# Seven weight loads of a decoder-layer kernel split at partition 120

## The chip, the cores and the metric

The kernel runs on one core of one Trainium2 chip. The metric is the device time of one execution in microseconds (us); the figure for a kernel is the median over several executions. The core has the engines PE (matrix products), DVE (vector), ACT (scalar functions), POOL and SP, and 16 DMA engines that move data between the chip's main memory and the on-chip buffers of 128 partitions.

## The reference

One decoder layer over 512 tokens of width 1024, in float32. Three parts follow one another:

```python
mix = token_mixer(x, ...)                          # gated recurrence and short convolution, W_out
x = layer_norm(ALPHA * x + mix, ln1_g, ln1_b)
x = layer_norm(ALPHA * x + peer(x, pk_w_q, pk_sub_keys, pk_u, pk_v), ln2_g, ln2_b)
x = x + sigmoid(x @ ple_w_gate) * (p @ ple_w_proj)
```

`peer` is a retrieval from 16384 experts of one neuron each. For each token and each of 8 heads a query (`x @ w_q`) is scored against two sets of 128 keys, the best 16 pairs are chosen, and for each chosen expert one row of `pk_u` and one row of `pk_v` is fetched: `h = gelu(u . x)`, and the sum over `softmax weight * h * v` is the result. That is 128 expert rows for each of the 512 tokens.

## The kernel before

The 512 tokens are four blocks (0 to 3) of 128, one token to a partition. Block 0 is taken through the mixer, the first normalization and the query scores ahead of the others, so that its experts can be fetched while the mixer still works on blocks 1 to 3.

**The gathers.** An expert's `u` and `v` lie side by side in one array `pk_uv`. One gather (`indirect_dma_start`, line 711, on POOL's queue) fetches for each of the 128 tokens of a block the `u|v` row of one chosen expert: 128 rows of 8 KB, 1 MB. There are 512 such "rows" r, 128 to a block, and the whole program after the start of the retrieval is written as a loop over r. The buffers `uv` form a ring of six; a seventh joins for the rows 91 to 127, and two others from row `QUERY_R` on. POOL issues gather r when the buffer's previous row has been used up.

**What uses a row.** DVE forms the dot product `u . x` (`dot`, line 1482) once the row has landed, ACT makes the gelu, the coefficient and a diagonal matrix of it (lines 957, 961, 969), and PE adds `coefficient * v` into an accumulator by two products with that diagonal matrix (`sum_v`, line 1993). For 155 of the rows DVE does the last step instead (lines 1493, 1495).

**The work between the rows.** The functions `tail_row` of each engine place the rest of the mixer of blocks 1 to 3, their queries and searches, and the end of a finished block (`fin_*`, `x2_turn`, `gate_mm`, `proj_mm`) at given rows. The searches of block b+1 run during block b.

**The weight loads.** All of them are issued by SP, in the order of the program, each after a wait for the buffer to be free. The query weights of blocks 1 to 3 are eight loads of 1 MB (`query_fetch(h)`, line 635, through `fetch`, line 548) into two buffers in turn. They are read by `query` (PE, line 1960), which waits for them by `loaded` (line 423): a semaphore of the buffer and the number that it has when the load is complete, 16 for each load that the buffer has seen. `query_fetch(0)` and `query_fetch(1)` come first, then the projection weights `w_ple`, then the gate weights `w_gate` of the last stage (4 MB, line 657), then the queries 2 to 7 with small loads and stores between them. `w_gate` is read by PE in `gate_mm` (line 2043, first at the end of block 0) and by ACT in `gate_hi` (line 1013, near the end); both wait for `gate_in` at 16.

**The end.** After row 511, DVE adds the last row (`last_sum`, line 1549), PE turns the result and forms the gate product in three parts (line 2163), and SP stores block 3 in three pieces (line 676).

Of the kernel before, what the change touches and what calls it, by code (L numbers as in the profile page):

```python
# [20 lines left out]
P = 128  # L21
# [11 lines left out]
def build(nc, x, x_t, p_t, w_a, w_in, vec_cols, w_branch_a, w_branch_b, w_out,  # L33
# [6 lines left out]
    PKH = sub_keys_t.shape[1] // 2  # L40
# [14 lines left out]
    with ctx:  # L55
# [4 lines left out]
        def place(name, shape, dt, offset):  # L60
            return nc.alloc_sbuf_tensor_at(name, [P] + shape, dt, offset=offset)
# [29 lines left out]
        def slot(i):  # L91

            if i < 4:
                return raw[:, i]
            if i < 6:
                return raw_w[:, i - 4]
            return raw_y[:, i - 6] if i < 8 else raw_g[:, i - 8]
# [83 lines left out]
        w_gate = place("w_gate", [KT, D], F32, o_mix + 32 * K)  # L181
# [38 lines left out]
        def sem(name):  # L220
            return ctx.enter_context(nc.semaphore(name))
# [7 lines left out]
        raw_in = [sem(f"raw_in{i}") for i in range(12)]  # L229
# [36 lines left out]
        gate_in, ple_in, ln2_in, p_in = sem("gate_in"), sem("ple_in"), sem("ln2_in"), sem("p_in")  # L266
# [152 lines left out]
        LOADS += [(("out", c), (c + 2) % 3) for c in range(4)]  # L419
        LOADS += [(("query", 1, h), h % 2) for h in range(PKH)]  # L420
        SLOT = dict(LOADS)

        def loaded(*name):

            names = [n for n, slot in LOADS if slot == SLOT[name]]
            return raw_in[SLOT[name]], 16 * (names.index(name) + 1)

        def blocks(pc):
            return range(*PIECES[pc])
# [57 lines left out]
        def bank(r):  # L487
            return BANK[r]
# [29 lines left out]
        def chunk_end(m):  # L518

            if m < 8:  # L520
                return USE["merge", 1, m // 2, 2 * (m % 2) + 1] + 1
            return USE["out", 1, m - 8, TB - 1] + 1
# [3 lines left out]
        def _(sp):  # L526
# [21 lines left out]
            def fetch(src, *name):  # L548
                sp.dma_start(slot(SLOT[name]), src).then_inc(raw_in[SLOT[name]], 16)

# [84 lines left out]
            def query_fetch(h):  # L635
                if h < 2:
                    sp.wait_ge(t_done, chunk_end(9 + h))
                else:
                    sp.wait_ge(t_done, USE["query", 1, h - 2, 1] + 1)
                fetch(pk_w_q[h], "query", 1, h)  # L640

            ov = out.rearrange("a (b p) d -> p (a b) d", p=P)

# [4 lines left out]
            def load_p(b):  # L648
                sp.dma_start(pT[:], p_t[b]).then_inc(p_in, 16)

            query_fetch(0)
            query_fetch(1)
            sp.wait_ge(t_done, chunk_end(11))
            sp.dma_start(w_ple[:], ple_w_proj).then_inc(ple_in, 16)

            sp.wait_ge(x1_done, TB)
            sp.dma_start(w_gate[:], ple_w_gate).then_inc(gate_in, 16)
            query_fetch(2)
            query_fetch(3)
            load_p(0)  # L660
# [55 lines left out]
        def _(act):  # L716
# [90 lines left out]
            def zh(n):  # L807

                m, kq = divmod(n, ZQ)
                if kq == 0:  # L810
                    for i in range(2):
                        act.wait_ge(*loaded(*TILES[m], i))
                if n == 2:
                    act.wait_ge(unit_done, A_UNITS)
                if n >= 4:
                    act.wait_ge(*z_read(n - 4))
                if z_buf(n) == 4:
                    act.wait_ge(oT_done, HEADS)
                if z_buf(n) == 5:
                    act.wait_ge(t_done, USE["cbt", 1] + 1)  # L820
                nc.scalar.activation(zw_hi[z_buf(n)][:].rearrange("p k (a n) -> p a k n", a=2),
                                     z_raw(m)[:, :, 2 * kq:2 * kq + 2, :], ACT.Copy).then_inc(zh_done, 1)
# [185 lines left out]
            def gate_hi(k):  # L1008

                if k == 0:  # L1010
                    act.wait_ge(gate_in, 16)
                    act.wait_ge(tk, TK * (ITEMS - 1) + 10)
                nc.scalar.activation(wg_hi[:, k, :], w_gate[:, k, :], ACT.Copy,
                                     scale=vecs[:, GAIN + k:GAIN + k + 1]).then_inc(wh_done, 1)
# [25 lines left out]
            for r in range(ROWS):  # L1040
                row(r)
                if r % BLOCK_ROWS == BLOCK_ROWS - 1 and r < ROWS - 1:
                    x_current(r // BLOCK_ROWS + 1)
                for i, rows in SEARCH:
                    if r == rows[9] + (i > 1):
                        exps_of(i)
                tail_row(r)
                b, k = divmod(r - BLOCK_ROWS, BLOCK_ROWS)
                if b >= 0:
                    if k == 2:  # L1050
                        root_of(b, x2_var, x2_root)
                    if k == FIN_TURN + 1:
                        x2_turn_out(b)
                    if k == FIN_GATE[-1] + 1:
                        gate_tanh(b, 0)
                        gate_tanh(b, 1)
                if r in C_ROW and C_ROW.index(r) % KT == KT - 1:
                    c_copy(C_ROW.index(r) // KT)
                if r in HI_ROW:
                    gate_hi(HI_ROW.index(r))  # L1060
# [645 lines left out]
        def _(pe):  # L1706
# [139 lines left out]
            def pair0(r, name, lhs):  # L1846

                t_free(r)
                for i in range(2):
                    pe.wait_ge(*loaded(*name, i))  # L1850
                    for k in range(KT):
                        last = T.matmul(B[bank(r)][:, i * CW:(i + 1) * CW], lhs[:, k, 0:P], slot(SLOT[name + (i,)])[:, k, :],
                                        start=(k == 0 and i == 0), stop=(k == KT - 1), skip_group_check=True)
                last.then_inc(t_done, 1)
# [35 lines left out]
            def unit_mm(n, k):  # L1890
                r = USE["unit", n]
                if k == 0:
                    if n == 0:
                        pe.wait_ge(xT_in, 16)
                    pe.wait_ge(*loaded("unit", n // 2))
                    t_free(r)
                half = n % 2
                last = T.matmul(B[bank(r)][:, 0:SEQ - P], slot(SLOT["unit", n // 2])[:, k, half * P:half * P + P],  # L1898
                                xT[:, k, P:], start=(k == 0), stop=(k == KT - 1), skip_group_check=True)
                if k == KT - 1:  # L1900
                    last.then_inc(t_done, 1)

            def merge(pc, c, i, ks=range(KT)):
# [4 lines left out]
                ab, half = i // 2, i % 2  # L1908
                w = slot(SLOT["merge", 2 * c + ab])
                r = USE["merge", pc, c, i]  # L1910
# [126 lines left out]
            def gate_mm(b, n):  # L2037
                i, k = divmod(n, KT)
                if n == 0:
                    pe.wait_ge(x2T_done, 2 * b + 2)  # L2040
                    if b == 0:
                        pe.wait_ge(gate_in, 16)
                last = T.matmul(B[6 + i][:], x2T[:, k, :], w_gate[:, k, i * 512:(i + 1) * 512],  # L2043
                                start=(k == 0), stop=(k == KT - 1), skip_group_check=True)
                if k == KT - 1:
                    last.then_inc(g_mm, 1)
# [81 lines left out]
            for r in range(ROWS):  # L2128
                if r <= JOBS_FIRST:
                    tail_row(r)  # L2130
                    if r > 0 and r - 1 not in SHARED:
                        sum_v(r - 1)
                if JOBS_FIRST <= r < ROWS - 1 and r not in SHARED:
                    sum_v(r)
                if r in ACC_ROW:
                    add_acc(ACC_ROW.index(r))
                if r > JOBS_FIRST:
                    tail_row(r)
                b, k = divmod(r - BLOCK_ROWS, BLOCK_ROWS)
                if b >= 0:  # L2140
                    if k == FIN_TURN:
                        x2_turn(b)
                    if k in FIN_GATE:
                        gate_mm(b, FIN_GATE.index(k))
                    if k in FIN_P:
                        proj_mm(b, FIN_P.index(k))
                if r in C_ROW:
                    c_matmul(C_ROW.index(r))
                if r == ROWS - 8:
                    for n in range(4):  # L2150
                        proj_mm(TB - 1, n)
# [70 lines left out]
```

## Time and profile before

| | |
|---|---|
| median of 3 runs | 1784.13 us (1782.55 to 1785.39) |
| span of the profiled execution | 1781.0 us |
| median less span | 3.1 us |
| PE, DVE, ACT, POOL busy | 1576.0, 1318.9, 776.5, 494.9 us |
| bytes moved by DMA | 655.39 MB, of which 536.90 MB by the 512 gathers |
| gathers issued from, to | 342.7 us to 1746.0 us |

The span runs from the first to the last instruction of the profiled execution. What lies around it is not told for that execution; against the median it is 3.1 us. An "idle before" names what ended the wait of an engine. The DMA share of a stretch is the mean busy share of the 16 DMA engines, so one engine that works alone is 1/16, or 0.06; since the packets of one engine overlap a little, 1.01 is a stretch in which none of the 16 rests.

### The profile page before, as it was taken

How to read it: one execution, taken by the hardware profiler on the slowest of the kernel's cores; microseconds unless marked ns; L12 is line 12 of the kernel's file. 1: busy time of each engine (PE TensorE's matmuls, PEld its weight loads, DVE VectorE, ACT ScalarE, POOL GpSimd, SP SyncE). 2: the span in 40 equal slices, each digit the busy share in tenths (PEclk: the TensorE clock that was granted, in tenths of full speed). 3: DMA queues.
4: the chain of work that ended last, by engine and by line, in shares of the span. 5: the costliest groups of instructions: out<-in, count | busy, mean ns of one | idle time of the engine just before them, and what ended most of it. 6: DMA issues, size and time to landing. Idle time of an engine off the chain costs nothing. (4 is left out here: it accounts for less than half of the span.)

```text
span 1781.0 us, 16986 instructions
## 1 busy us (share of the span) xinstructions
PE 1576.0 (88%) x5000; PEld 875.8 (49%) x5000; DVE 1318.9 (74%) x2797; ACT 776.5 (44%) x1933; POOL 494.9 (28%) x528
## 2 busy tenths in 40 slices
PE   8999999999999997989788667788898878787778
PEld 7888888866555575544344222333333323222224
DVE  4454588589988999678878886876666687766666
ACT  6666695322222225343334434444444443444453
POOL 0000000122222232323333443333333333333331
PEclk9999999999999999999899899999999999999999
DMA  5113289799999999999999999999999999999994
GB/s 213 66 66 141 98 321 398 275 422 421 407 421 421 421 415 398 424 413 418 417 410 421 421 422 421 421 422 421 421 422 421 421 401 423 421 421 421 422 420 173
DMA packets 94933, 655.39 MB, mean 368 GB/s; under 512 B 10368, under 2 KB 14208, under 8 KB 17152
## 3 DMA queue, kind: packets, MB, share of 16 engines
q0 software_dynamic: 73728, 536.90, 72.7%
q1 hardware_dynamic: 20832, 116.96, 16.8%
q8 instruction: 37, 0.61, 0.1%
q10 hardware_dynamic: 288, 0.52, 0.1%
q14 instruction: 48, 0.39, 0.1%
HBM read 652.25 MB, written 2.10 MB: 367 GB/s over the span
## 5 line engine op out<-in xcount | busy, mean ns | idle before, releaser
L1993 PE MATMUL psum<-uv,diag 128*128 128x512 f32 x1424 | 711.1, 629 | 190.3 <-ACT diag L969 186.9
L1482 DVE CUSTOM_DVE_ANT_0 uv<-uv,psum 128x1024 f32<-128x1024 f32 x512 | 623.2, 1218 | 297.1 <-DMA uv<-in_pk_uv,idx 291.2
L711 POOL DMA_INDIRECT uv<-in_pk_uv,idx x512 | 492.5, 962 | 1251.3 <-PE psum L1993 566.5
L1993 PEld LDWEIGHTS psum<-uv,diag 128*128 128x128 f32 x1424 | 257.9, 195 | 612.4 <-ACT diag L969 392.9
L957 ACT ACTIVATE gelu<-dots 128x1 f32<-128x1 f32 x512 | 103.5, 202 | 782.0 <-DVE dots L1482 779.6
L1898 PE MATMUL psum<-xT,raw 128*128 128x384 f32 x640 | 208.7, 487 | 0.8 <-DMA raw<-in_w_in 0.8
L1495 DVE SCALAR_TENSOR_TENSOR oT<-uv,coef,oT 128x1024 f32<-128x1024 f32 x151 | 193.3, 1280 | 3.3 <-ACT coef L961 3.3
L1898 PEld LDWEIGHTS psum<-xT,raw 128*128 128x128 f32 x640 | 121.0, 191 | 82.5 <-DMA raw<-in_w_in 1.4
L961 ACT ACTIVATE coef<-gelu,weight 128x1 f32<-128x1 f32 x512 | 150.9, 295 | 16.7
L969 ACT ACTIVATE diag<-ident,coef 128x128 f32<-128x128 f32 x356 | 143.0, 402 | 11.6
L1734 PE MATMUL psum<-xTh,w_hi 128*128 128x512 f32 x248 | 98.7, 398 | 0.0
L1734 PE MATMUL psum<-xTl,w_hi 128*128 128x512 f32 x248 | 96.9, 391 | 0.0
L1734 PE MATMUL psum<-xTh,w_lo 128*128 128x512 f32 x248 | 96.7, 390 | 0.0
L1960 PE MATMUL psum<-oT,raw 128*128 128x384 f32 x256 | 91.5, 488 | 0.0
L1096 DVE TENSOR_TENSOR w_lo<-raw_a,w_hi 128x1024 fp32r<-128x1024 f32 x32 | 39.2, 1225 | 69.3 <-ACT w_hi L726 69.0
L1960 PEld LDWEIGHTS psum<-oT,raw 128*128 128x128 f32 x256 | 49.0, 192 | 45.5 <-issue 25.5
L1734 PEld LDWEIGHTS psum<-xTl,w_hi 128*128 128x128 f32 x248 | 46.6, 188 | 10.0
L1734 PEld LDWEIGHTS psum<-xTh,w_lo 128*128 128x128 f32 x248 | 46.7, 188 | 9.1
L1734 PEld LDWEIGHTS psum<-xTh,w_hi 128*128 128x128 f32 x248 | 46.7, 188 | 8.9
L2043 PE MATMUL psum<-w_gate,x2T 128*128 128x512 f32 x96 | 47.9, 593 | 0.0
L726 ACT ACTIVATE w_hi<-raw_a 128x1024 fp32r<-128x1024 f32 x32 | 34.0, 1061 | 31.4 <-PE psum L1734 27.9
L957 ACT ACT_TABLE_LOAD x35 | 44.9, 1283 | 0.6
(248 smaller groups left out, 1723.0 us busy)
## 6 DMA issues: line engine op xcount, KB each, us to landing
raw<-in_w_in SPq DMA_DIRECT2D x32, 1024.0 KB, 9.0
raw_a<-in_w_a SPq DMA_DIRECT2D x12, 1024.0 KB, 4.7
raw<-in_pk_w_q SPq DMA_DIRECT2D x10, 1024.0 KB, 9.0
raw_y<-in_w_in SPq DMA_DIRECT2D x8, 1024.0 KB, 6.7
raw<-in_w_branch_a SPq DMA_DIRECT2D x8, 1024.0 KB, 8.6
uv<-in_pk_uv,idx POOLq DMA_INDIRECT x512, 14.6
raw<-in_w_out SPq DMA_DIRECT2D x6, 1024.0 KB, 9.2
raw_w<-in_pk_w_q SPq DMA_DIRECT2D x6, 1024.0 KB, 6.7
```

The source lines that it names most:

```text
L711: pool.indirect_dma_start(row_uv(r)[:], None, pk_uv, bass.IndirectOffsetOnAxis(idx[:, i % 2, j:j + 1], 0)).then_inc(row_loaded(r)[0], 16)
L957: nc.scalar.activation(gelu[:, r % 4:r % 4 + 1], dots[:, r % 32:r % 32 + 1], ACT.Gelu).then_inc(gelu_done, 1)
L961: nc.scalar.activation(coef[:, r % 8:r % 8 + 1], gelu[:, r % 4:r % 4 + 1], ACT.Copy, scale=weight[:, i % 2, j:j + 1]).then_inc(coef_done, 1)
L969: nc.scalar.activation(diag[:, n % DR, :], ident[:], ACT.Copy, scale=coef[:, r % 8:r % 8 + 1]).then_inc(diag_done, 1)
L1096: V.tensor_tensor(w_lo[:, s], raw_a[:, slot, half], w_hi[:, s].bitcast(F32), ALU.subtract).then_inc(lo_done, 1)
L1482: V.tensor_tensor_reduce(u, u, x_cur[:], 1.0, 0.0, ALU.mult, ALU.add, dots[:, r % 32:r % 32 + 1]).then_inc(dot_done, 1)
L1495: V.scalar_tensor_tensor(out=acc, in0=v, scalar=c, in1=acc, op0=ALU.mult, op1=ALU.add).then_inc(acc_step, 1)
L1734: last = T.matmul(B[bk][:], w[:, s, k, :], xx[:, k, :], start=(k == 0 and i == 0), stop=(k == KT - 1 and i == 2))
L1898: last = T.matmul(B[bank(r)][:, 0:SEQ - P], slot(SLOT["unit", n // 2])[:, k, half * P:half * P + P], xT[:, k, P:], start=(k == 0), stop=(k ...
L1960: last = T.matmul(B[bank(r)][:, 0:n], w[:, k, a * P:a * P + P], turned[:, k, :], start=(k == 0), stop=(k == KT - 1), skip_group_check=True)
L1993: last = T.matmul(B[i][:], diag[:, n % DR, :], row_uv(r)[:, D + i * 512:D + (i + 1) * 512], start=(r in FIRST), stop=last_of_block, skip_g ...
L2043: last = T.matmul(B[6 + i][:], x2T[:, k, :], w_gate[:, k, i * 512:(i + 1) * 512], start=(k == 0), stop=(k == KT - 1), skip_group_check=True)
```

## The change

Seven loads become two transfers each: the gate weights, and the query weights 2 to 7 of blocks 1 to 3. The first transfer of each carries the partitions 0 to 119, the second the partitions 120 to 127. Both transfers add 16 to the same semaphore, so a split load counts 32: `loaded` sums 32 for a split load and 16 for any other, and the two waits for `gate_in` ask for 32.

```diff
         SLOT = dict(LOADS)
+        IN_TWO = [("query", 1, h) for h in range(2, PKH)]
+        TWO = (slice(0, 120), slice(120, P))
...
             names = [n for n, slot in LOADS if slot == SLOT[name]]
-            return raw_in[SLOT[name]], 16 * (names.index(name) + 1)
+            return raw_in[SLOT[name]], sum(32 if n in IN_TWO else 16 for n in names[:names.index(name) + 1])
...
                     sp.wait_ge(t_done, USE["query", 1, h - 2, 1] + 1)
-                fetch(pk_w_q[h], "query", 1, h)
+                if ("query", 1, h) in IN_TWO:
+                    for part in TWO:
+                        s = SLOT["query", 1, h]
+                        sp.dma_start(slot(s)[part], pk_w_q[h][part]).then_inc(raw_in[s], 16)
+                else:
+                    fetch(pk_w_q[h], "query", 1, h)
...
             sp.wait_ge(x1_done, TB)
-            sp.dma_start(w_gate[:], ple_w_gate).then_inc(gate_in, 16)
+            for part in TWO:
+                sp.dma_start(w_gate[part], ple_w_gate[part]).then_inc(gate_in, 16)
...
-                    act.wait_ge(gate_in, 16)
+                    act.wait_ge(gate_in, 32)
...
-                        pe.wait_ge(gate_in, 16)
+                        pe.wait_ge(gate_in, 32)
```

The program's order on PE, DVE, ACT and POOL stays as it was. On SP the place of the seven loads reads as follows before the change (`raw` is the buffer of the query weights, `pT` the last stage's input of a block, `x` a finished block):

```order
L657 DMA w_gate<-in_ple_w_gate 128x8192
L549 DMA raw<-in_pk_w_q 128x2048 x2
L649 DMA pT<-in_p_t 128x256
L663 DMA ln_bias<-in_ln_b 128x1024
L549 DMA raw<-in_pk_w_q 128x2048 x3
L646 DMA out_x<-x_135 128x1024
L649 DMA pT<-in_p_t 128x256
L549 DMA raw<-in_pk_w_q 128x2048
```

And the same place with the change:

```order
L665 DMA w_gate<-in_ple_w_gate 120x8192
L665 DMA w_gate<-in_ple_w_gate 8x8192
L645 DMA raw<-in_pk_w_q 120x2048
L645 DMA raw<-in_pk_w_q 8x2048
L645 DMA raw<-in_pk_w_q 120x2048
L645 DMA raw<-in_pk_w_q 8x2048
L656 DMA pT<-in_p_t 128x256
L671 DMA ln_bias<-in_ln_b 128x1024
L645 DMA raw<-in_pk_w_q 120x2048
L645 DMA raw<-in_pk_w_q 8x2048
```

No transfer has changed its place; each of the seven is followed at once by a second one of eight partitions.

## Rows read from the trace of the kernel before

**Rows 1.** Busy time by stretch: us, engines busy (instructions), PE clock, DMA share, GB/s.

```profile
709.00:920.00 211.00, 187.34 (x524) 94.20 (x524) 161.37 (x362) 84.62 (x253) 70.62 (x74) 0.97 1.01 415
920.00:1000.00 80.00, 65.46 (x173) 31.34 (x174) 66.42 (x150) 34.11 (x102) 31.83 (x34) 0.95 1.01 421
1000.00:1400.00 400.00, 326.62 (x694) 125.91 (x693) 288.45 (x709) 170.62 (x511) 151.16 (x159) 0.98 1.01 421
1400.00:1480.00 80.00, 64.41 (x138) 24.41 (x137) 60.41 (x149) 36.65 (x107) 31.25 (x33) 0.96 1.00 411
1480.00:1740.00 260.00, 207.88 (x427) 75.22 (x426) 181.44 (x420) 116.65 (x336) 99.90 (x103) 0.99 1.01 421
```

**Rows 2.** Waits between 1500 and 1740 us: us in total, times, longest.

```profile
POOL uv L711 <- PE psum L1993: 141.4, 91, 4.3
DVE uv L1482 <- DMA uv<-in_pk_uv,idx: 71.0, 78, 2.2
```

**Rows 3.** DVE's timeline at the end: start, us, instruction [idle before <-releaser].

```profile
1748.96 1.22 DVE L1482 CUSTOM_DVE_ANT_0 uv<-uv,psum 128x1024 f32<-128x1024 f32 x1 [1.25 <-DMA uv<-in_pk_uv,idx]
...
1761.27 1.22 DVE L1482 CUSTOM_DVE_ANT_0 uv<-uv,psum 128x1024 f32<-128x1024 f32 x1 [1.23 <-DMA uv<-in_pk_uv,idx]
```

**Rows 4.** Busy time by stretch of 1 us at the end; the last two columns count here.

```profile
1752.00:1753.00 1.00, 1.00 (x4) 0.52 (x3) 0.68 (x2) 0.26 (x2) 0.00 (x0) 1.00 0.55 229
1753.00:1754.00 1.00, 1.00 (x3) 0.38 (x2) 0.10 (x1) 0.64 (x2) 0.00 (x0) 1.00 0.31 131
1754.00:1755.00 1.00, 1.00 (x4) 0.43 (x3) 1.00 (x1) 0.00 (x0) 0.00 (x0) 1.00 0.14 57
1755.00:1756.00 1.00, 1.00 (x4) 0.52 (x3) 0.13 (x2) 0.77 (x3) 0.00 (x0) 1.00 0.14 57
1756.00:1757.00 1.00, 1.00 (x3) 0.38 (x2) 0.67 (x1) 0.13 (x1) 0.00 (x0) 1.00 0.08 33
1757.00:1758.00 1.00, 1.00 (x4) 0.38 (x2) 0.56 (x2) 0.37 (x2) 0.00 (x0) 1.00 0.06 25
1760.00:1761.00 1.00, 0.60 (x2) 0.00 (x0) 0.04 (x2) 0.87 (x3) 0.00 (x0) 1.00 0.04 16
```

**Rows 5.** SP's timeline of issues from 640 to 1000 us.

```profile
709.61 0.33 SPq L657 DMA_DIRECT2D w_gate<-in_ple_w_gate  x1
732.18 22.16 SPq L549 DMA_DIRECT2D raw<-in_pk_w_q  x2
795.39 73.38 SPq L549 DMA_DIRECT2D raw<-in_pk_w_q  x3
909.35 0.33 SPq L549 DMA_DIRECT2D raw<-in_pk_w_q  x1
```

**Rows 6.** DMA issues: count, KB each, median us to landing; then queues: packets, MB, share.

```profile
w_gate<-in_ple_w_gate SPq DMA_DIRECT2D x1, 4096.0 KB, 16.7
raw<-in_pk_w_q SPq DMA_DIRECT2D x10, 1024.0 KB, 9.0
pT<-in_p_t SPq DMA_DIRECT2D x4, 128.0 KB, 11.2
...
q8 instruction: 37, 0.61, 0.1%
q14 instruction: 48, 0.39, 0.1%
```

**Rows 7.** PE's timeline: first product with query weights 2; first with gate weights.

```profile
769.42 1.46 PE L1960 MATMUL psum<-oT,raw 128*128 128x384 f32 x4
...
807.91 1.02 PE L2043 MATMUL psum<-w_gate,x2T 128*128 128x512 f32 x2
```

**Rows 8.** The tile uv, gathers issued in 920:1000, then in 1500:1740, then in the whole span.

```profile
DMA to landing us min/median/max: 7.8/9.8/15.3
...
DMA to landing us min/median/max: 12.5/15.3/16.3
...
DMA to landing us min/median/max: 6.7/14.6/17.9
```

## Prediction

> **What bounds the kernel now.** I read the views from the coarse to the fine: busy time by stretch, then the waits of a steady stretch, then the end microsecond by microsecond.
>
> By stretch [rows 1], the DMA share is 1.01 at 421 GB/s from 920 to 1400 us and again from 1480 to 1740: no DMA engine rests, and more bytes cannot pass. 709 to 920, where the seven loads lie, has 1.01 too, at 415 GB/s. No compute engine is full there; PE comes closest. The waits say the same [rows 2]: between 1500 and 1740 us DVE waits 78 times, 71.0 us in all, for a gather to land, and POOL waits 141.4 us for buffers to be handed back, that is, as many gathers as there are buffers are always under way. The gather stream bounds the kernel, and its speed is that of 16 engines together: 421 / 16 = 26.3 GB/s each.
>
> At the end it is no longer the 16 together. The last six dot products, from 1748.96 to 1761.27 us, stand 2.46 us apart, each after some 1.2 us of waiting for a landing [rows 3]. In that time the engines stop one after the other [rows 4]: the share is 0.55 in 1752 to 1753, 0.14 at 57 GB/s in 1754 to 1756 (two engines), and 0.04 to 0.08 at 16 to 33 GB/s from 1756 to 1761 (one engine; 1/16 is 0.06). A gather lands when the last engine has brought its share. So **one engine is late**, and the end of the kernel hangs on it alone. How late: in 1757 to 1760.6 it is alone, 3.6 us; the 33 GB/s of 1756 to 1757 is little more than one engine's rate, so up to 1.0 us comes on top. I take 4.2 us behind the second, which itself stays about 2 us behind the others. What the span has after the last dot, 1781.0 - 1761.3 = 19.7 us, the change does not touch.
>
> **The change, part by part.** The order on SP is as before with seven transfers more. Each takes SP 0.33 us to issue [rows 5], 2.3 us in all, and SP does nothing but wait in between. Behind them in the order stand the loads of `pT` and of the bias and a store; a few tenths of a microsecond later they are still early for the end of a block. These cost nothing; if the cover were gone, 0.33 us each.
>
> A split load is complete when its second transfer has landed. No row shows a transfer of eight partitions; the nearest are a small load of 128 KB, 11.2 us to landing, and the whole query load, 9.0 [rows 6]. The second lands at worst as late as another whole load, 9.0 us more. The shortest cover is that of query 2: issued at 732.2, landed some 9 us later, first read at 769.4, so 28 us; the gate weights are issued at 709.6, land 16.7 us later and are first read at 807.9 [rows 5, 6, 7]. Nobody waits for them: 0.
>
> What remains is which engine carries what. The bytes are the same: 4096 KB and six times 1024 KB [rows 6]. The trace does not tell how a transfer of 120 partitions is laid on the engines, so both ends: if it is spread as evenly as one of 128, nothing changes, 0. If each engine keeps eight partitions, 120 fill fifteen engines and the sixteenth gets nothing; it loses 256 + 6 x 64 = 640 KB, at 26.3 GB/s 24.9 us of work. The second transfer's eight partitions then go as one each to eight engines: 32 + 6 x 8 = 80 KB more for each, 3.1 us. By the Trainium skill, "DMA: Bandwidth & Descriptors", section on why a DMA increments its semaphore by 16, a load from this queue uses the largest number of engines up to 16 that divides the partitions, the lowest-numbered ones: 15 for 120 and 8 for 8. No run here shows it; by that rule the case of 24.9 and 3.1 holds, with the last engine relieved and the first eight loaded. Without it I still take that case, since fifteen groups of eight are what remains of the sixteen that an even share of 128 gives.
>
> Now what the 24.9 us are worth, if the relieved engine is the late one. It cannot spend them as lead: an engine that has finished every gather issued has nothing to do. Of gathers issued between 920 and 1000 us, behind the last of the seven loads, the landing takes 9.8 us in the median, 7.8 at least; the lowest of the whole span is 6.7 [rows 8]. So the engine leaves that stretch ahead of the last one by 9.8 less 7.8 to 6.7, 2.0 to 3.1 us; from there to the end no engine rests but around 1400 to 1480 (411 GB/s, share 1.00) [rows 1], and it falls behind as it did before. It then ends 2.0 to 3.1 us earlier, more if it was itself among the last at 920, which no row shows.
>
> The other limit is the second engine, 4.2 us ahead of the late one. If it is one of the eight, it has up to 3.1 us more to do in 709 to 920; the stretch has little rest to absorb it (415 for 421 GB/s over 211 us is 3.0 us per engine, part of it slow packets, not rest). So it ends 4.2 - 3.1 = 1.1 us before the old end at worst, 4.2 at best; the middle is 2.65. Both limits meet near 2.6, and this is my sum: **0 + 0 - 2.6 us**. The dots, the buffers and the next gathers follow the landing, and PE, which in the last microseconds still catches up (1.00 busy to 1758 [rows 4]), moves along since its products follow the same rows. What is late next is the second engine.
>
> Against the profiled execution this is 1781.0 - 2.6 = 1778.4 us; the runs' median lies 3.1 us above that span, so 1784.1 - 2.6 = **1781.5 us**.
>
> **Rivals.**
>
> *The second late engine is not loaded either.* Then the end comes with it, 4.2 us earlier, 1779.9 us, provided the lead of the late one is over 3.1, which asks that it was among the last at 920. For it: only half of the engines get more. Against it: the lead bounds above.
>
> *Nothing happens.* The late engine is one of those that are neither relieved nor loaded, or the transfers are spread evenly after all, or the lead is spent before 1000 us. The end stays: 1784.1 us, with 1 us either way. For it: the loads end before 920 us, and the stretch from there to 1740 us, in which no engine rests [rows 1], is not touched. The Trainium skill, same page, section "Rules for kernel authors", says of two transfers to disjoint partition halves: "Don't bother"; they share the same engines, and one transfer of 128 partitions is best. By that rule the seven splits bring nothing, 1784.1 us or a little over. That the bytes here are as before agrees with it; that one engine alone works at the end [rows 4] is a thing which that rule does not reckon with.
>
> *The late engine is one of the eight that get more.* Then it has 3.1 us of work added in a stretch in which it does not rest, and the whole gather stream waits for it: 1784.1 + 3.1 = 1787.2 us, or 1785.6 if half is absorbed where the stretch runs under 421 GB/s. It decides as soon as the late engine is loaded at all. What makes the engine late is not shown: the queues of instruction packets, 0.61 and 0.39 MB [rows 6], would do if they fell on few engines: one engine's share of them by even spreading is 0.06 MB or 2.4 us, and all of the smaller one is 14.8 us. The Trainium skill, same page, section "Latency and other measured facts", calls the engines 7 and 15 usually slower and gives no sure cause. The trace agrees that two engines end after the rest, and does not number them; by that rule the late one is either the relieved engine (the forecast) or one of the eight (this rival).
>
> **How the numbers follow.** 0.2% of 1784 is 3.6 us, about what a measurement of this kernel can tell from no change. Forecast, the late engine relieved and the second one loaded: 0.48, at 1781.5 with 1780.0 to 1783.2 as its own range; nearly all of it lies within 0.2%, 0.07 goes to faster by more. Second engine free as well: 0.18, 1779.9, nearly all faster. Nothing: 0.21, within. Late engine loaded: 0.13; its sum, 1785.6 to 1787.2, lies just under the 1787.7 from which it would count as slower, and transfers in uneven shares may cost a little beside it, so I count 0.08 as slower and 0.05 within. So faster 0.25, same 0.67, slower 0.08. The range must leave no more than 2 in 10 outside: from 1778.6, a little under the case of 4.2, to 1786.4, which takes in half of the loaded case.
>
> **What would show it.** In the changed kernel's profile: SP issues seven transfers more in 709 to 910 us, and the waits of PE and ACT show none for the weights. In the last microseconds of the gather stream the stretch with a share of 0.06 is shorter than 4 us or gone, and the one with 0.14 stays or widens; the last dot starts 2 to 3 us earlier; the time from it to the end is 19.7 us again. If the lone stretch is as long as before, the late engine was not relieved; if it is longer by up to 3 us, it was loaded. If the lone stretch goes and the last dot does not come earlier, the gain was lost between 709 and 920 to the eight loaded engines; that would be seen as a lower rate there than 415 GB/s with the dots behind. I am wrong at the root if PE or ACT waits for the second transfer of a load.

## The result and the profile after

The changed kernel takes 1827.91 us (median of 4 runs, 1827.74 to 1828.08) against 1783.83 us for the kernel before (median of 4 runs): 44.1 us more, ratio 1.0248 with a 95% interval of 1.0236 to 1.026. The forecast was 1781.5 us, and the range ended at 1786.4. The change is slower, and by more than ten times what the rival on the slow side had priced. The profiled execution has a span of 1826.3 us, 45.3 us more than before.

**Where the time went.** Busy time by stretch of the kernel after, to be read beside [rows 1] (engines busy, PE clock, DMA share, GB/s):

```profile
709.00:735.00 26.00, 22.55 (x71) 11.50 (x70) 10.99 (x19) 9.76 (x28) 7.50 (x8) 1.00 1.01 252
735.00:760.00 25.00, 2.40 (x7) 1.18 (x6) 4.22 (x6) 1.77 (x6) 0.29 (x1) 0.62 0.96 226
760.00:800.00 40.00, 37.05 (x108) 19.09 (x106) 29.54 (x85) 16.02 (x48) 14.39 (x15) 0.94 1.01 372
800.00:920.00 120.00, 100.33 (x270) 49.43 (x268) 90.14 (x193) 45.76 (x131) 36.47 (x39) 0.94 1.01 374
920.00:1000.00 80.00, 61.72 (x164) 29.93 (x164) 57.17 (x131) 28.71 (x91) 28.24 (x29) 0.94 1.01 391
1000.00:1400.00 400.00, 321.31 (x696) 126.62 (x696) 294.87 (x714) 168.94 (x506) 153.02 (x161) 0.97 1.01 421
1400.00:1480.00 80.00, 67.93 (x144) 26.38 (x144) 53.78 (x138) 35.23 (x108) 29.03 (x31) 0.98 1.01 420
1480.00:1740.00 260.00, 206.61 (x434) 75.85 (x434) 187.26 (x460) 114.03 (x338) 98.63 (x103) 0.99 1.00 416
```

The last two columns tell it. The DMA share is 1.01, or 0.96 in one stretch, so the engines are as busy as before; but they move 252 and 226 GB/s where the kernel before had 415. Busy engines that move little more than half the bytes: their packets take longer. The bytes missed against 415 GB/s (421 behind 920 us) are 26 x 163 + 25 x 189 + 40 x 43 + 120 x 41 + 80 x 30 = 18.0 MB, which at 421 GB/s are 42.8 us of the 45.3. After 1000 us the stream runs much as it did: the dip that the kernel before has in 1400 to 1480 us (411 GB/s) comes some 40 us later and falls into the last stretch (416).

The places with the losses are those of the split loads. SP's timeline after (start, us, instruction), beside [rows 5]:

```profile
711.90 0.73 SPq L665 DMA_DIRECT2D w_gate<-in_ple_w_gate  x2
736.72 46.71 SPq L645 DMA_DIRECT2D raw<-in_pk_w_q  x4
...
822.24 85.24 SPq L645 DMA_DIRECT2D raw<-in_pk_w_q  x6
...
947.40 0.70 SPq L645 DMA_DIRECT2D raw<-in_pk_w_q  x2
```

How long a packet takes can be worked out from the rows on the queues (packets, MB, their time as a share of 16 engines; q0 carries the gathers, q1 SP's loads). Before, 709 to 735 us:

```profile
q0 software_dynamic: 912, 6.64, 62.0%
q1 hardware_dynamic: 144, 4.19, 37.6%
```

After, 711 to 735 us:

```profile
q1 hardware_dynamic: 110, 3.60, 70.1%
q0 software_dynamic: 302, 2.19, 31.5%
```

Before, the gate weights' 4.19 MB are 128 rows of 32 KB; 37.6% of 16 engines over 26 us is 156.4 us, so 1.22 us a row. After, 3.60 MB are 110 rows, and 70.1% of 16 engines over 24 us is 269.2 us: 2.45 us a row, **twice as long**. The gathers' rows of 8 KB, on the same engines, go from 0.32 us (62.0% of 416 us for 810 rows) to 0.45 us (31.5% of 384 us for 267). Only a third as many of them pass in about the same time.

The gathers issued between 709 and 735 us, before and then after (the tile uv):

```profile
DMA to landing us min/median/max: 14.7/16.1/17.9
```

```profile
DMA to landing us min/median/max: 18.3/39.7/40.7
```

So everything that lives on the gathers stands still. Waits between 700 and 760 us after (us in total, times, longest):

```profile
PEld psum L2001 <- ACT diag L977: 34.8, 8, 23.2
DVE uv L1490 <- DMA uv<-in_pk_uv,idx: 34.3, 3, 19.7
```

DVE waits 34.3 us in three pieces for landings, PE's weight loads wait for the diagonal matrices that need DVE's dots. PE and ACT never wait for a split load itself: between 709 and 1000 us the only compute engine that waits for a DMA is DVE, for gathers. PE's first product with query weights 2 and its first with the gate weights, beside [rows 7]:

```profile
767.01 4.11 PE L1968 MATMUL psum<-oT,raw 128*128 128x384 f32 x12
...
837.18 1.02 PE L2051 MATMUL psum<-w_gate,x2T 128*128 128x512 f32 x2
```

The first comes no later than before (769.42); the second does, because block 0 itself ends later.

**The end.** Stretches of 1 us after, beside [rows 4]:

```profile
1799.00:1800.00 1.00, 1.00 (x4) 0.52 (x3) 0.76 (x1) 0.00 (x0) 0.00 (x0) 1.00 0.43 180
1800.00:1801.00 1.00, 1.00 (x3) 0.40 (x3) 0.47 (x2) 0.46 (x2) 0.00 (x0) 1.00 0.14 57
1801.00:1802.00 1.00, 1.00 (x4) 0.41 (x3) 0.31 (x1) 0.43 (x2) 0.00 (x0) 1.00 0.08 33
...
1805.00:1806.00 1.00, 0.95 (x3) 0.12 (x1) 0.38 (x2) 0.52 (x3) 0.00 (x0) 1.00 0.06 25
```

and the last dot, beside [rows 3]:

```profile
1806.61 1.22 DVE L1490 CUSTOM_DVE_ANT_0 uv<-uv,psum 128x1024 f32<-128x1024 f32 x1 [1.23 <-DMA uv<-in_pk_uv,idx]
```

The lone engine is still there, for some 5 us from 1801 to 1806 where it had 3.6 and up to 1.0 more. The last dot starts 45.3 us later, and from it to the end there are 19.7 us again.

How many engines a transfer used can be read from the page's count of packets on SP's queue, before and then after:

```profile
q1 hardware_dynamic: 20832, 116.96, 16.8%
```

```profile
q1 hardware_dynamic: 20881, 116.96, 17.6%
```

The bytes are the same, the packets 49 more. A whole query load, taken alone in an experiment below, has 144 packets: 128 rows and one packet for each of 16 engines. Seven loads with 15 and 8 engines instead of 16 make 7 x (15 + 8 - 16) = 49. So fifteen and eight engines were used, which fits the layout that the prediction took, fifteen engines with eight partitions each and eight with one. It was the speed of those engines that was not as taken.

### The profile page after: what moved, and what is told of

It is laid out like the page before. It is cut to its first block and busy times, and to the rows that moved or that the text cites. A ratio compares the mean times of both kernels' runs of the same rounds, so it can differ in the third digit from the quotient of the medians.

```text
span 1826.3 us, 16993 instructions
## 1 busy us (share of the span) xinstructions
PE 1580.6 (87%) x5000; PEld 876.2 (48%) x5000; DVE 1318.0 (72%) x2797; ACT 776.2 (43%) x1933; POOL 494.8 (27%) x528
## 5 line engine op out<-in xcount | busy, mean ns | idle before, releaser
L969 ACT ACTIVATE coef<-gelu,weight 128x1 f32<-128x1 f32 x512 | 150.9, 295 | 16.7
L1968 PEld LDWEIGHTS psum<-oT,raw 128*128 128x128 f32 x256 | 49.5, 194 | 46.5 <-issue 26.7
L1742 PEld LDWEIGHTS psum<-xTl,w_hi 128*128 128x128 f32 x248 | 46.5, 188 | 10.0
```

The source lines that it names most:

```text
L969: nc.scalar.activation(coef[:, r % 8:r % 8 + 1], gelu[:, r % 4:r % 4 + 1], ACT.Copy, scale=weight[:, i % 2, j:j + 1]).then_inc(coef_done, 1)
L1742: last = T.matmul(B[bk][:], w[:, s, k, :], xx[:, k, :], start=(k == 0 and i == 0), stop=(k == KT - 1 and i == 2))
L1968: last = T.matmul(B[bank(r)][:, 0:n], w[:, k, a * P:a * P + P], turned[:, k, :], start=(k == 0), stop=(k == KT - 1), skip_group_check=True)
```

## The experiments

**The theories.** The rows so far show none of them; the experiments are to tell them apart. Theory 1 (ports): the DMA engines reach the 128 partitions over a number of ways of fixed speed, and in one transfer of all 128 partitions each engine has a way of its own. In any other cut, engines whose partitions lie on the same way share it: half speed for two, a quarter for four; and the gathers, which use the same engines and ways, slow down too. Theory 2: a transfer on fewer than sixteen engines is slow by itself. Theory 3: the small transfer of eight partitions is what costs. Theory 4: two transfers cost more than one. Theory 5: the rows' places in main memory are what counts. Each kernel is compared with the kernel before on the same chip.

**1. Halves.**

```diff
-        TWO = (slice(0, 120), slice(120, P))
+        TWO = (slice(0, 64), slice(64, P))
```

> The seven loads split at partition 64 instead of 120; everything else as in the change. Theory 1 (ports: engines that write consecutive partitions meet on the same way into SBUF, two to one way): both halves still pair the engines up, the packets of the loads take about twice as long as in one transfer of 128, and the time is some 30 to 45 us over the kernel before (about 1814 to 1829 us). Theory 2 (a transfer on fifteen engines is slow by itself, sixteen would not be): as before, 1780 to 1788 us. Theory 3 (the transfer of only 8 partitions on eight engines is what costs): as before, 1780 to 1788 us. Theory 4 (two transfers on a queue instead of one cost by their number): as the change, about 1828 us.

Measured: 1821.77 us against 1783.25, ratio 1.0208 (1.0191 to 1.0225), 38.5 us more. Busy time by stretch, and the row of SP's queue in 709 to 735 us:

```profile
709.00:735.00 26.00, 22.73 (x70) 11.54 (x67) 9.74 (x18) 8.67 (x26) 7.46 (x8) 1.00 1.02 232
735.00:760.00 25.00, 4.37 (x5) 1.85 (x6) 6.03 (x9) 3.17 (x11) 1.25 (x2) 0.52 0.97 275
```

```profile
q1 hardware_dynamic: 123, 3.51, 67.8%
```

3.51 MB are 107 rows of 32 KB; 67.8% of 416 us for them is 2.64 us a row. SP's queue has 20944 packets here, 112 more than before: 7 x 16, so sixteen engines in both transfers, four partitions each, and no small one. Theories 2 and 3 are out as the main cause.

**2. Columns.**

```diff
-        TWO = (slice(0, 120), slice(120, P))
+        TWO = ((slice(None), slice(0, KT - 1)), (slice(None), slice(KT - 1, KT)))
```

> The seven loads still as two transfers each, but both of all 128 partitions: seven of the eight column blocks of a partition in the first, the eighth in the second. Theory 1 (ports): as before, 1780 to 1788 us, gate packets near 1.2 us again in effect, no stretch under 370 GB/s between 709 and 920. Theories 2 and 3: as before too. Theory 4 (the number of transfers): as the change, about 1828 us.

Measured: 1783.78 us against 1783.25, ratio 1.0002 (0.9992 to 1.0011). The same stretches:

```profile
709.00:735.00 26.00, 25.08 (x77) 12.87 (x76) 14.30 (x21) 9.94 (x32) 8.44 (x9) 0.98 0.95 391
735.00:760.00 25.00, 22.66 (x79) 12.70 (x77) 20.26 (x55) 11.70 (x33) 8.60 (x9) 1.00 1.01 420
```

```profile
q1 hardware_dynamic: 288, 4.19, 40.0%
```

40.0% of 416 us for the bytes of 128 rows is 1.30 us a row. Seven transfers more cost nothing that can be measured: theory 4 is out. The cost lies in which partitions a transfer has.

**3 and 4. Gate weights alone, query weights alone.** In the first, `IN_TWO` is empty; in the second, `w_gate` is loaded whole.

> Only the gate weights are split at 120, the six query weights are loaded whole. If the losses simply add (as the delay of the gathers read row by row in the trace of the change has it): 21 us over the kernel before, 1802 to 1807 us, with the low rate only between 709 and some 765 us. If the loss is from the crowding of all seven loads: under 10 us.

> Only the six query weights are split at 120, the gate weights are loaded whole. If the losses add: 3.9 us each, 23 us over the kernel before, 1804 to 1810 us. If the gate weights are the whole cause and the queries only late behind them: within 5 us of the kernel before.

Measured: 1801.07 us, ratio 1.0099 (1.0082 to 1.0115), 17.8 us more; and 1811.95 us, ratio 1.0159 (1.0142 to 1.0176), 28.7 us more. The sum is 46.5 us against 44.1 for both together: the losses add, to within 2.4 us. The shares expected were a little off, 21 and 23; each query load costs 28.7 / 6 = 4.8 us, not 3.9.

**5. Another cut: 112 and 16 partitions.**

```diff
-        TWO = (slice(0, 120), slice(120, P))
+        TWO = (slice(0, 112), slice(112, P))
```

> The seven loads as partitions 0 to 111 and 112 to 127, seven rows and one row on each of sixteen engines. Theory 1 (ports): counted row by row over the ways into SBUF, a load takes 12 rows' time where whole takes 8, two halves 16 and the change 20; halves cost 38.5 us, so 4/8 of it, some 19 us: 1797 to 1808 us. Theory 2 (fifteen engines): as before, 1780 to 1788 us. If any split of the partitions costs alike: 1820 us and over.

Measured: 1813.80 us, ratio 1.0180 (1.0164 to 1.0195), 30.5 us more. That is over the 1808 of theory 1's count and under the 1820 of "any split alike": neither bound holds it. The order holds (112 and 16 costs less than halves, halves less than 120 and 8), and sixteen engines do not save it, so theory 2 falls a second time. The count of rows on the ways leaves out the gathers, which write there too at all times; the size of the cost does not follow from it.

**6 and 7. Loads by themselves.** To see the transfers without gathers, four loads of 1 MB between 313 and 345 us were cut in several ways, each waited for before the next. The pieces are

```diff
+        CLOSE = [slice(c, c + 8) for c in range(0, P, 8)]
+        APART = [slice(32 * g + c, 32 * g + 32, 4) for g in range(4) for c in range(4)]
...
+            def pieces(to, parts, src, of, sem):
+                for part, rows in zip(parts, of):
+                    sp.dma_start(to[part], src[rows]).then_inc(sem, 16)
```

> The kernel before, with four loads of 1 MB each taken apart where nothing else is moved (310 to 345 us, before the first gather), each waited for before the next is issued. Query weights 0 of block 0: sixteen transfers of eight neighbouring partitions; query weights 1: sixteen transfers of eight partitions four apart; keys: two halves; query weights 2: sixteen transfers into eight neighbouring partitions again, but from rows four apart in memory (so these weights land in other rows, and what is computed from them is another thing). An 8 KB row takes 0.31 us when its way into SBUF is free. Theory 1 (ports): neighbouring partitions put four engines on each of two ways, 16 rows x 4 x 0.31 = 20 us at some 53 GB/s; four apart, each engine has a way of its own, 5 us, or as long as SP needs to issue sixteen (6 to 7 us), 150 to 210 GB/s; halves 5 us at 210 GB/s; query weights 2 again 20 us at 53 GB/s. Theory 2 (few or fifteen engines are slow by themselves): neighbouring and four apart alike. Theory 5 (it lies in the rows' places in memory): query weights 2 as fast as query weights 1, in 5 to 7 us.

> The same place, the four loads in other pieces. Query weights 0: whole; query weights 1: 120 and 8 partitions as in the change; keys: 112 and 16; query weights 2: sixteen transfers into partitions four apart from neighbouring rows in memory (so these weights land in other rows). Theory 1 (ports), with one row of 8 KB at 0.31 us on a free way: whole 2.5 us at 400 GB/s and more; 120 and 8: 16 rows' time and then 4, 6.2 us, 200 falling to 50 GB/s; 112 and 16: 12 rows' time, 3.7 us; query weights 2 as long as SP needs to issue sixteen, 5 to 7 us. Theory 2 (fifteen engines slow by themselves): 112 and 16 as fast as whole. Theory 5 (places in memory): query weights 2 in 20 us.

Rows on SP's queue, one for each load. Whole, then 120 and 8:

```profile
q1 hardware_dynamic: 144, 1.05, 58.7%
...
q1 hardware_dynamic: 151, 1.05, 64.0%
```

Halves (the stretches here are 5.0, 7.0 and 6.4 us long):

```profile
q1 hardware_dynamic: 160, 1.05, 73.5%
```

For the same 1.05 MB the engines were busy 58.7% of 16 x 5.0 = 47.0 us when whole, 71.7 us at 120 and 8, 75.3 us as halves. Full microseconds in the middle of the whole load, and then of the 120 and 8:

```profile
316.00:317.00 1.00, 1.00 (x6) 0.81 (x6) 0.98 (x1) 0.98 (x1) 0.00 (x0) 1.00 1.05 442
321.00:322.00 1.00, 1.00 (x6) 0.81 (x5) 0.00 (x0) 0.00 (x0) 0.00 (x0) 1.00 1.05 254
```

All engines busy in both, 442 and 254 GB/s. So the cut slows the load by itself, without a gather near. With the pieces of eight partitions, neighbouring and four apart were both done in some 12 us where 20 and 6 were expected. That expectation was missed, and the two times are alike for different reasons. SP issued the sixteen neighbouring pieces in 6.4 us and then waited 7.2 us for them; the pieces four apart took it 10.8 us to issue, and it waited 1.8 us. (The 0.7 us an issue, of which the expectation for the gate weights below speaks, is that of the pieces four apart alone.) The rows differed, 85.5 us of engine time (41.1% of 16 x 13.0) against 55.3 (28.8% of 16 x 12.0), but the factor of four was not there. Neighbouring partitions written from rows four apart took 100.7 us (43.1% of 16 x 14.6), with the first gathers at their end, so the places in memory did not make them fast either. Of the rest, 112 and 16 partitions took 56.5 us of engine time (69.2% of 16 x 5.1), between whole and the others, as counted (the halves' 75.3 and the 71.7 of 120 and 8 stand in the other order than the two kernels' times, which the count does not explain); and four apart from neighbouring rows 51.8 us for 0.98 MB, no slower than from rows four apart.

**8 to 11. The gate weights in pieces of eight partitions.** The same two sets of pieces with rows of 32 KB, which last longer than the issue; the queries are whole. All four kernels use eight engines (20944 packets on SP's queue, 112 more than before: 16 x 8 - 16), sixteen transfers and the same bytes; they differ in where the rows go and where they come from.

```diff
-            sp.dma_start(w_gate[:], ple_w_gate).then_inc(gate_in, 16)
+            for part, rows in zip(CLOSE, CLOSE):
+                sp.dma_start(w_gate[part], ple_w_gate[rows]).then_inc(gate_in, 16)
```

with `(APART, APART)`, `(CLOSE, APART)` and `(APART, CLOSE)` in the other three, and the waits for `gate_in` at 256.

> Only the gate weights taken apart (the query weights whole): sixteen transfers of eight neighbouring partitions, 32 KB a row, on eight engines. The earlier quiet run had 8 KB rows and one issue each 0.7 us, too fine to tell; these rows are four times as long. A row takes 1.21 us where its way into SBUF is free. Theory 1 (ports): four engines on each of two ways at a time; eight rows of 8 KB took 0.825 us against 0.309 in the quiet run, and 4 times would be the full price, so 16 rows take between 52 and 78 us where whole takes 10: 35 to 70 us over the kernel before. Theory 2 (few engines): eight engines with 16 rows instead of 8, some 10 us over, the same as for partitions four apart.

> The same sixteen transfers of eight partitions and as many bytes, on the same eight engines, but of partitions four apart. Theory 1 (ports): each of the eight engines has a way of its own in a transfer; what is left is that eight engines carry 16 rows instead of 8 (9.7 us) and that half the rows go over ways that the gathers of other engines use: 8 to 22 us over the kernel before, at any rate less than half of what neighbouring partitions cost. Theory 2 (few engines), or if sixteen transfers cost by their number: the same as neighbouring partitions.

> Into eight neighbouring partitions, but from rows four apart in memory (so the gate's weights land in other rows and the gate is computed from a mixed matrix; all else is as it was). Theory 1 (ports on the SBUF side): as slow as neighbouring partitions from neighbouring rows, within 5 us. Theory 5 (places in memory): as partitions four apart from rows four apart.

> Into partitions four apart, but from neighbouring rows in memory (the gate is again computed from a mixed matrix). Theory 1 (ports on the SBUF side): as fast as partitions four apart from rows four apart, within 5 us. Theory 5 (places in memory): as slow as neighbouring partitions.

Measured, two runs each, against 1784.1 us:

| into partitions | from rows | us | ratio (95% interval) |
|---|---|---|---|
| neighbouring | neighbouring | 1844.03 | 1.034 (1.031 to 1.037) |
| neighbouring | four apart | 1843.64 | 1.0338 (1.0226 to 1.0449) |
| four apart | four apart | 1805.86 | 1.0126 (1.0096 to 1.0155) |
| four apart | neighbouring | 1804.37 | 1.0117 (1.0088 to 1.0147) |

Rows on SP's queue between 710 and 732 us, for neighbouring partitions and then for four apart:

```profile
q1 hardware_dynamic: 66, 1.18, 37.9%
```

```profile
q1 hardware_dynamic: 152, 2.62, 33.6%
```

With the rows in memory exchanged, neighbouring partitions and then four apart:

```profile
q1 hardware_dynamic: 72, 1.31, 42.4%
```

```profile
q1 hardware_dynamic: 150, 2.59, 32.0%
```

1.18 MB are 36 rows, 37.9% of 352 us for them is 3.7 us a row; 2.62 MB are 80 rows at 1.5 us. With the places exchanged, 40 rows take 3.7 us each and 79 rows 1.4 us. Before it was 1.22. The places in memory do not matter: the times per row say so. The total of the second kernel says less, since its two runs lie 16 us apart (1835.43 and 1851.86 us) and its closeness to the first is chance; but both stand 28 us or more above the runs with partitions four apart. The number of engines does not make 60 us out of 22, and the partitions do. Theory 1 alone foresaw all four, if not the full factor of four for a row (3.7 / 1.22 = 3.0). What is left at four apart, 21.8 us, fits its reading too: eight engines carry twice the rows, 9.7 us, and the rest would be rows that go to partitions which other engines' gathers write. That second part is argued; no run shows it.

The Trainium skill, "SBUF — State Buffer", section "Door 1: The DMA port swizzle (why `[64,N]` ≈ `[32,N]`)", states such ways: 16 ports of eight partitions each, four neighbouring ones and the four that lie 32 further. By that rule eight neighbouring partitions lie on two ports and eight partitions four apart on eight. The runs agree, by 3.7 and 1.5 us a row. By the same section the partitions 0 to 63 reach only eight of the 16 ports; the halves' 2.64 us a row, 2.2 times the whole one's, agree as well. The Trainium skill, "DMA: Bandwidth & Descriptors", section "The descriptor swizzle", has each engine of a transfer of 128 partitions write one port. No run here shows which port an engine writes; that rows took 1.22 us in the whole transfer and longer in every cut along the partitions is what that rule would give. For the change itself the port map is not enough: partitions 0 to 119 reach all 16 ports of it. The 2.45 us a row would follow if each of the fifteen engines wrote its eight partitions in order and all kept step, since they would then write eight ports at a time. No run shows that, so for 120 and 8 the theory is argued from the other cuts.

**12. A relief that leaves the loads whole.** The forecast's gain was to come from relieving the late engine. This kernel tried that late in the stream, with stores.

```diff
+        SEVENS = [slice(32 * g + c, 32 * g + 28, 4) for g in range(4) for c in range(4)]
+        SEVENS += [slice(28 + c, P, 32) for c in range(4)]
...
-                sp.dma_start(ov[:, b, :], x2[:]).then_inc(stored, 16)
+                for part in (SEVENS if b else [slice(None)]):
+                    sp.dma_start(ov[part, b, :], x2[part]).then_inc(stored, 16)
```

> The kernel before, with all loads whole; the stores of blocks 1 and 2 (512 KB each at 1195 and 1521 us) go as 16 transfers of seven partitions four apart and four of four partitions, on the engines that the smallest transfers use: nine engines are relieved of 64 KB together (2.5 us at 26.3 GB/s), four carry 96 KB more (3.7 us). If the engine that is late at the end of the gathers is one of the nine, and what it is relieved of late in the stream reaches the end: the lone stretch of 5 us before the last dot is some 2.5 us shorter and the time 1781 to 1782 us. If relief is lost on the way: 1783 to 1785 us and the lone stretch as it was. If the late engine is one of those loaded: the lone stretch 3.7 us longer, 1787 us.

Measured: 1787.23 us against 1783.30, ratio 1.0021 (1.0012 to 1.0031). The end:

```profile
1760.00:1761.00 1.00, 1.00 (x3) 0.38 (x2) 0.00 (x0) 0.90 (x3) 0.00 (x0) 1.00 0.12 49
...
1765.00:1766.00 1.00, 0.52 (x3) 0.06 (x1) 0.00 (x0) 0.82 (x3) 0.00 (x0) 1.00 0.04 16
```

```profile
1766.12 1.22 DVE L1486 CUSTOM_DVE_ANT_0 uv<-uv,psum 128x1024 f32<-128x1024 f32 x1 [1.23 <-DMA uv<-in_pk_uv,idx]
```

The time is that of the case in which the late engine is one of those loaded, but the lone stretch is not 3.7 us longer, as that case would have it. The loss lies earlier, behind each of the two stores. The stretches behind them, here and then in the kernel before:

```profile
1220.00:1515.00 295.00, 254.00 (x553) 99.83 (x552) 206.20 (x519) 128.82 (x385) 111.01 (x116) 0.99 1.00 415
1545.00:1740.00 195.00, 154.51 (x313) 54.94 (x312) 130.03 (x308) 86.95 (x253) 73.44 (x77) 0.98 1.01 417
```

```profile
1220.00:1515.00 295.00, 255.34 (x555) 101.24 (x555) 206.10 (x519) 127.68 (x382) 110.95 (x117) 0.98 1.01 418
1545.00:1740.00 195.00, 154.44 (x315) 54.62 (x314) 132.34 (x308) 89.06 (x255) 74.15 (x78) 0.99 1.01 421
```

295 x 3 / 418 + 195 x 4 / 421 = 4.0 us. So the loss was paid while the stream ran, and the lone stretch at the end stayed; the 3.7 us more that four engines carry would account for it. The relief of the other nine brought nothing. That the late engine is among the loaded ones fits, but the pieces themselves may have held up gathers; this stays open.

## Why the prediction was wrong

- **The bound** was read rightly: the gather stream sets the time, and each microsecond that it lost between 709 and 1000 us stands in the total (42.8 of 45.3 us).
- **The issues** at 0, right: 0.73 us for a pair, and SP does little else.
- **The landing of the second transfers** at 0, right: no engine waits for a split load. But its bound, 9.0 us later at worst, did not hold. Between 738 and 760 us SP's queue still moved 1.31 MB, that is, query weights 2 and eight rows of the gate weights; these were thus under way 26 us after their issue, where the whole load had landed after 16.7. The cover saved the term. All of query weights 2 had moved by 756 us, 11 us before their first read (767.0 us), where the cover had been 28 us.
- **"if it is spread as evenly as one of 128, nothing changes, 0"; the sixteenth engine relieved "at 26.3 GB/s".** This is the step that failed: the third term of the sum, which engine carries what. The numbers of engines were right (15 and 8), but the price was worked out with each engine at its full rate in every case. That rate, 421 / 16, was read from whole loads and gathers. In the cut loads a 32 KB row took 2.45 us instead of 1.22, and the gathers beside it 0.45 instead of 0.32. The term is +44 us instead of -2.6. No row of the kernel before showed a transfer of 120 partitions, and both ends that I gave it were ends of a share of bytes. The rate, which the edit could change as well, was taken as unchanged without a reason.
- **The -2.6 us.** Not seen. The lone stretch at the end is as long as before, here and in the experiments on the loads. By the prediction's own sign that says that the late engine was not relieved, or that a lead from 709 to 947 us is gone by 1800; the runs don't separate the two. The kernel with columns, in which no engine is relieved, ends like all the others.
- **The rival "late engine loaded"** had the sign, and for the wrong reason: it priced 3.1 us of bytes. The rival **"nothing happens"** came with a rule of the Trainium skill, "DMA: Bandwidth & Descriptors", section "Rules for kernel authors", that two transfers to disjoint partition halves bring nothing. Two halves brought no gain here, as it says; of the loss of 38.5 us that they brought it tells nothing.
- **The rule that spoke against this change** is that of the Trainium skill, "SBUF — State Buffer", in the section on the port swizzle cited above, and the prediction did not weigh it. By it two halves would run at half speed; that the same holds for 120 partitions needs the engines to keep step, as said there. An estimate of what half speed costs, worked out with rows of before: the gate weights' 4096 KB [rows 6] take 10 us at 421 GB/s [rows 1], each of the six query loads 2.5; a second time as much is 10 + 6 x 2.5 = 25 us, without what the gathers lose beside them. That is not 44 us, but it has the sign and the order of size.

No version beat the kernel before. By theory 1 a cut that leaves an engine out moves the others to partitions off their own way; a relief that avoids this was not tried on any load.

## What to carry to other kernels

Where a kernel is bound by DMA, a cut of a load along the partitions can cost far more than its bytes or its number of transfers: load all 128 partitions in one transfer, and if it must be cut, cut along the columns, which cost nothing here. A DMA share of 1.0 does not say that the rate is at its peak: read the GB/s beside it, and the time of a row (its queue's share x 16 x stretch / rows). And when an edit makes a transfer of a shape that the trace does not have, bound its rate as well as its bytes.

## What the runs showed that I had not expected

- The same eight engines with the same bytes take 1.5 or 3.7 us for a row of 32 KB, by the partitions that they write at the same time; the rows' places in memory change nothing (3.7 and 3.7 us, 1.5 and 1.4 us).
- Slow loads slow the gathers too: between 711 and 735 us, the gathers moved 2.19 MB where they had moved 6.64 in 26 us before.
- The lone engine's 4 to 5 us at the end of the stream were there in each kernel whose end was read, whether 44 us had been lost before or none.
